# An encoder block with a mixture of experts on 8 cores: weights as float32 pieces, another order on PE, fewer bytes in the expert blocks

**Profiler page.** The page is one execution under the profiler, slowest core; times in us unless marked ns, Lnnn a source line. Parts: engine busy times, 40 slices in busy tenths (PEclk is TensorE's granted clock), DMA queues, the critical chain, the costliest instruction groups (busy, mean ns, idle before and its releaser), DMA issues.

```text
span 1777.7 us, 34603 instructions; the slowest of 8 cores (1708.9 to 1777.7 us)
## 1 busy us (share of the span) xinstructions
PE 1263.2 (71%) x9858; PEld 844.8 (48%) x9858; DVE 841.6 (47%) x1929; ACT 655.8 (37%) x1294; POOL 704.6 (40%) x1035
## 2 busy tenths in 40 slices
PE   2579988988889999889889874376878777770000
PEld 1356666666667666666666652133434334330000
DVE  2236555555555555555455544143444434332455
ACT  1336444544634544454453431142434334330000
POOL 4334443433433444344343324343444434414343
PEclk8689999999999999999999986698999989995555
DMA  9998689678887977976887692788979789958999
GB/s 199 181 159 125 108 114 125 89 102 128 95 127 102 114 116 93 132 90 102 119 93 91 81 102 65 220 271 274 310 249 337 255 279 304 305 184 283 308 323 337
DMA packets 86597, 315.15 MB, mean 177 GB/s; under 512 B 22125, under 2 KB 25582, under 8 KB 80512
## 3 DMA queue, kind: packets, MB, share of 16 engines
q0 software_dynamic: 43328, 167.47, 49.6%
q1 hardware_dynamic: 38480, 128.70, 30.6%
q10 hardware_dynamic: 4608, 16.78, 2.3%
HBM read 389.99 MB, written 143.16 MB: 300 GB/s over the span
## 4 chain that ended last, share of the span: by engine, by line
PE 47%; DMA 14%; issue 12%; DVE 11%; ACT 7%; another core or an unknown queue 6%; POOL 2%; DVEq 1%; ACTq 0%; POOLq 0%; SPq 0%
PE ps L418 8%; DMA arena<-y_scr,arena 7%; PE ps L586 6%; PE ps L605 6%; PE ps L442 5%; PE ps L339 3%; PE ps L407 3%; DMA arena<-web_scr,arena 3%; PE ps L328 3%; DMA arena<-w_in 3%; PE ps L432 2%; PE ps L367 2%; PE ps L429 2%; PE ps L308 2%
## 5 line engine op out<-in xcount | busy, mean ns | idle before, releaser
L418 PE MATMUL ps<-arena 128*128 128x256 bf16 x2048 | 266.3, 284 | 6.1 <-DVE arena L996 6.0
L418 PEld LDWEIGHTS ps<-arena 128*128 128x128 bf16 x2048 | 206.3, 102 | 44.6 <-issue 9.7
L586 PE MATMUL ps<-arena 128*128 128x512 bf16 x768 | 204.8, 413 | 16.0 <-DMA arena<-web_scr,arena 13.7
L1365 POOL TENSOR_TENSOR arena<-arena 128x256 bf16<-128x256 f32 x128 | 92.3, 725 | 306.1 <-DVE arena L996 289.1
L1463 POOL DMA_INDIRECT arena<-web_scr,arena x96 | 95.6, 996 | 235.7 <-PE ps L605 211.1
L605 PE MATMUL ps<-arena 128*128 128x512 bf16 x384 | 107.7, 406 | 84.7 <-ACT arena L852 74.5
L996 DVE SCALAR_TENSOR_TENSOR arena<-arena,ps 128x512 f32<-128x512 bf16 x128 | 87.6, 688 | 165.5 <-PE ps L432 158.5
L748 ACT ACTIVATE arena<-ps 128x512 bf16<-128x512 f32 x128 | 76.2, 596 | 235.8 <-PE ps L418 186.9
L1267 DVE SCALAR_TENSOR_TENSOR arena<-arena,ps 128x256 f32<-128x256 bf16 x96 | 40.5, 422 | 214.2 <-ACT arena L862 152.3
L586 PEld LDWEIGHTS ps<-arena 128*128 128x128 bf16 x768 | 80.5, 105 | 126.8 <-issue 50.6
L328 PE MATMUL ps<-arena 128*128 128x256 bf16 x1024 | 127.1, 278 | 15.3 <-DMA arena<-w_in 13.3
(11 more groups left out here) (204 smaller groups left out, 2451.4 us busy)
## 6 DMA issues: line engine op xcount, KB each, us to landing
web_scr<-we_l POOLq DMA_DIRECT2D x32, 1536.0 KB
y_scr<-arena SPq DMA_DIRECT2D x96, 512.0 KB
arena<-x SPq DMA_DIRECT2D x64, 512.0 KB, 6.1
out<-arena SPq DMA_DIRECT2D x32, 512.0 KB
arena<-out SPq DMA_DIRECT2D x32, 512.0 KB
out<-arena ACTq DMA_DIRECT2D x32, 512.0 KB
h_scr<-arena SPq DMA_DIRECT2D x32, 256.0 KB
arena<-w_in POOLq DMA_DIRECT2D x3, 2048.0 KB, 66.6
```

Of the source, the lines that this page charges most:

```text
L418: ins = e.matmul(pg[:, half * 256:(half + 1) * 256], lhsT=Win[:, k, base + m * 128:base + (m + 1) * 128], rhs=hT[s % 2][:, k, :], start=(k ...
L586: ins = e.matmul(psb[1 + t % 2][:, :], lhsT=XT[t % 3][:, k, :], rhs=Wge[w][:, k, :], start=(k == 0), stop=(k == 7))
L1365: e.tensor_tensor(out=mergedT[:, m, :], in0=m12[m % 2][:, 0:256], in1=m12[m % 2][:, 256:512], op=ALU.add).then_inc(sem["pool_merge"], 1)
```

**Starting point.**

| what | before |
|---|---|
| time, median of 3 (range) | 1768.29 us (1766.62 to 1794.38) |
| the profiled execution: its time, span of its slowest core | 1779.24 us, 1777.7 us |
| spans of the cores | 1708.9 to 1777.7 us |
| busy PE / DVE / ACT / POOL | 71% / 47% / 37% / 40% |
| first matmul group of the projections (L339) begins | 49.88 us |
| expert blocks | from about 1127 to 1600 us |
| final gathers and sums | from about 1600 us to the end |
| DMA by queues q0 (GpSimd, software) and q1 (hardware) | 167.47 MB and 128.70 MB |

**Computes.**

```python
def reference(x, ...):                       # x: (8, 4096, 1024)
    h = rmsnorm(x, norm1_g)
    proj = h @ w_in                          # width 4352
    q, k, v, cb, cc, cx, g_attn, g_conv = split(proj)      # 512,128,128,512,512,512,1024,1024
    q = partial_rope(rmsnorm(q, q_norm_g)); k = partial_rope(rmsnorm(k, k_norm_g))
    attn = windowed_gqa(q, k, v, attn_sink)  # |i-j| <= 128, 8 heads, 2 key heads
    conv = cb * (conv3(cc * cx, conv_w) + conv_b)
    merged = sigmoid(g_attn) * (attn @ w_attn_proj) + sigmoid(g_conv) * (conv @ w_conv_proj)
    x = x + merged @ w_out
    h2 = rmsnorm(x, norm2_g)
    # top 1 of 4 groups, then top 2 of its 8 experts (32 experts, hidden width 256)
    return x + hierarchical_moe(h2, ...)     # hid = silu(xb @ w_gate[e]) * (xb @ w_up[e]); hid @ w_down[e]
```

**Patch.**

1. `w_in`, `w_a`, `w_c` and `w_out` are loaded as 13 float32 pieces by the sync engine through hardware queues into three staging buffers (one is the later place of the residual tiles and others, one is Wout's, one that of Wa and Wc). ScalarE casts the first half of each piece's row groups to bfloat16, VectorE the second half; the gain of the first norm is multiplied in there. The normalisation of x then needs only the scalar.
2. The casts of expert weights start one iteration later.
3. On PE `q_transposes(n, 1)` moves behind the next branches and gates; on VectorE `q_norm(n, 1)` moves behind the last two convolution steps.
4. `hid_transposes(t - 1)` stands after four of the eight matmuls of `gate_up(t)`, not behind all eight.
5. The sixth chain of blocks (blocks 80 to 95) is stored by an indirect DMA of GpSimd, whose index puts rows of padding out of bounds; the rows of these blocks are filled with zeros by 16 stores in the first part's loop.
6. Of the 32 residual tiles of the last part, 10 are loaded at the end of the first part, 12 (instead of 22) during the blocks.
7. The first weights' gather is issued behind the gather of token numbers.

```diff
+        PIECES = [(w_in_piece(K0, CB0), 0), (w_in_piece(CC0, CX0), 1), (w_in_piece(CX0, GA0), 2), (w_in_piece(Q0, K0), 0),
+                  (w_in_piece(CB0, CC0), 1), (w_in_piece(GA0, GA0 + 512), 2), (w_in_piece(GC0, GC0 + 512), 0),
+                  (w_in_piece(GA0 + 512, GC0), 1), (w_in_piece(GC0 + 512, PW), 2),
+                  ((w_a.rearrange("(c p) n -> p c n", p=128), Wa, False), 0), ((w_c.rearrange("(c p) n -> p c n", p=128), Wc, False), 1),
+                  ((w_out[0:512, :].rearrange("(c p) n -> p c n", p=128), Wout[:, 0:4, :], False), 0),
+                  ((w_out[512:D, :].rearrange("(c p) n -> p c n", p=128), Wout[:, 4:8, :], False), 0)]
...
@@ block.tensor
                 branches(it, 0)
                 gates(it, 3)
-                q_transposes(n, 1)
                 branches(it, 1)
                 gates(it, 4)
+                q_transposes(n, 1)
...
                 for k in range(8):
+                    if k == 4 and t >= 1:
+                        hid_transposes(t - 1)
                     ins = e.matmul(psb[1 + t % 2][:, :], lhsT=XT[t % 3][:, k, :], rhs=Wge[w][:, k, :], start=(k == 0), stop=(k == 7))
...
                 gate_up(t)
-                if t >= 1:
-                    hid_transposes(t - 1)
                 token_transposes(t + 2)
...
@@ block.scalar
+            def weight_cast(n):
+
+                b, count, src = staged(n)
+                (_, dst, gain), half = PIECES[n][0], PIECES[n][0][1].shape[1] // 2
+                e.wait_ge(sem["dstg%d" % b], 16 * count)
+                if n == 0:
+                    e.wait_ge(sem["c_g1c"], 16)
+                if n >= 9:
+                    e.wait_ge(sem["dve_w"], 11 if n >= 11 else 9)
+                for k in range(half):
+                    ins = e.activation(out=dst[:, k, :], in_=src[:, k, :], func=AF.Copy, scale=g1c[:, k:k + 1] if gain else 1.0)
+                ins.then_inc(sem["act_w"], 1)
...
@@ block.vector
-                e.scalar_tensor_tensor(out=hb[r], in0=xt[r], scalar=rs1[r], in1=g1b, op0=ALU.mult, op1=ALU.mult).then_inc(sem["dve_h"], 1)
+                e.tensor_scalar(out=hb[r], in0=xt[r], scalar1=rs1[r], scalar2=None, op0=ALU.mult).then_inc(sem["dve_h"], 1)
...
                 conv(it, 1)
-                q_norm(n, 1)
                 conv(it, 2)
                 conv(it, 3)
+                q_norm(n, 1)
...
+            e.tensor_tensor(out=yrow, in0=w0[:, b0:NB], in1=wsk[:, b0:NB], op=ALU.add).then_inc(sem["dve_yrow"], 1)
...
@@ block.gpsimd
-                for ex in range(2 * s, 2 * s + 2):
+                if s == 0:
+                    return
+                if s == 1:
+                    e.wait_ge(sem["act_w"], NP)
+                for ex in range(2 * s - 2 + min(max(s - 2, 0), 2), 2 * s + min(max(s - 1, 0), 2)):
...
-            for c0, c1, nm in ((K0, CB0, "w_kv"), (CC0, GA0, "w_u"), (Q0, K0, "w_q"), (CB0, CC0, "w_cb"), (GA0, GC0, "w_g"), (GC0, PW, "w_g")):
-                e.dma_start(out=Win[:, :, c0:c1], in_=w_in[:, c0:c1].rearrange("(k p) n -> p k n", p=128)).then_inc(sem[nm], 16)
...
+            def results(t):
+
+                w, b = step_block(t)
+                if w < SCAT:
+                    return
+                e.wait_ge(sem["act_y"], t + 1)
+                e.wait_ge(sem["dve_y"], t + 1)
+                e.indirect_dma_start(out=y_d[:, :], out_offset=bass.IndirectOffsetOnAxis(ap=yrow[:, b - SCAT * CL:b - SCAT * CL + 1], axis=0),
+                                     in_=yb[t % YR], in_offset=None, bounds_check=last_y, oob_is_err=False).then_inc(sem["dyp%d" % (t % YR)], 16)
...
@@ block.sync
+            def piece(n):
+                b, count, dst = staged(n)
+                if count >= 2:
+                    m = max(m for m in range(n) if PIECES[m][1] == b)
+                    e.wait_ge(sem["act_w"], m + 1)
+                    e.wait_ge(sem["dve_w"], m + 1)
+                e.dma_start(out=dst, in_=PIECES[n][0][0]).then_inc(sem["dstg%d" % b], 16)
...
+                if it == NS:
+                    e.wait_ge(sem["pool_merge"], 8 * NS)
+                    for i in range(X2E):
+                        e.dma_start(out=x2p[i], in_=out[i * 128:(i + 1) * 128, :]).then_inc(sem["dx2p"], 16)
...
+                for b in range(SCAT * CL + it - 1, NB, NS) if it >= 1 else ():
+                    e.dma_start(out=y_d[b * 128:(b + 1) * 128, :], in_=zrows_d).then_inc(sem["zy"], 16)
...
-                e.dma_start(out=y_d[b * 128:(b + 1) * 128, :], in_=yb[t % YR]).then_inc(sem["dys%d" % (t % YR)], 16)
-                if t % 4 == 0 and t // 4 < X2N:
-                    e.dma_start(out=x2p[t // 4], in_=out[t // 4 * 128:(t // 4 + 1) * 128, :]).then_inc(sem["dx2p"], 16)
+                if w < SCAT:
+                    e.dma_start(out=y_d[b * 128:(b + 1) * 128, :], in_=yb[t % YR]).then_inc(sem["dys%d" % (t % YR)], 16)
+                i = X2E + t // 6
+                if t % 6 == 5 and i < X2N:
+                    e.dma_start(out=x2p[i], in_=out[i * 128:(i + 1) * 128, :]).then_inc(sem["dx2p"], 16)
```

More of the change, by code:

```diff
@@ L251, in build_nc @@
         ab = [rflat[:, r * 4096:(r + 1) * 4096].bitcast(F32).rearrange("p (c d) -> p c d", c=2) for r in range(CR)]
-        x2p = [M.alloc(D, F32) for _ in range(X2N)] + [wflat[:, r * 2048:(r + 1) * 2048].bitcast(F32) for r in range(NT - X2N)]
+        x2b = []
+        for _ in range(X2N):
+            x2b.append((M.off >= in_use_until_last_router, M.alloc(D, F32)))
+        x2p = [a for free, a in x2b if free] + [a for free, a in x2b if not free] + [wflat[:, r * 2048:(r + 1) * 2048].bitcast(F32) for r in range(NT - X2N)]
+        assert sum(free for free, a in x2b) >= X2E
         tg = [M.alloc(256) for _ in range(2)]
@@ L262, in step_block, with y_stored, w_in_piece, staged @@
             return t % NCH, (t % NCH) * CL + t // NCH
+        def y_stored(t):
+            mine = [u for u in range(t % YR, t + 1, YR) if (step_block(u)[0] < SCAT) == (step_block(t)[0] < SCAT)]
+            return sem["%s%d" % ("dys" if step_block(t)[0] < SCAT else "dyp", t % YR)], 16 * len(mine)
+        def w_in_piece(c0, c1):
+            return w_in[:, c0:c1].rearrange("(k p) n -> p k n", p=128), Win[:, :, c0:c1], True
+        PIECES = [(w_in_piece(K0, CB0), 0), (w_in_piece(CC0, CX0), 1), (w_in_piece(CX0, GA0), 2), (w_in_piece(Q0, K0), 0),
[4 more added lines that the diff above has]
+                  ((w_out[512:D, :].rearrange("(c p) n -> p c n", p=128), Wout[:, 4:8, :], False), 0)]
+        NP = len(PIECES)
+        P_KV, P_U, P_Q, P_CB, P_G0, P_G1, P_AC = 1, 3, 4, 5, 7, 9, 11
+        def staged(n):
+            b = PIECES[n][1]
+            (src, dst, gain), rows = PIECES[n][0], PIECES[n][0][1].shape[1]
+            cols = dst.shape[2]
+            return b, sum(1 for m in range(n + 1) if PIECES[m][1] == b), stage[b][:, 0:rows * cols].rearrange("p (k n) -> p k n", k=rows)
         F_of = {}
@@ L781, in _ @@
                 x_square(it + 2, 0)
+                if it == 0:
+                    weight_cast(4)
                 v_copy(n)
+                if it == -1:
+                    weight_cast(1)
+                    weight_cast(2)
+                if it == 0:
+                    weight_cast(5)
                 exps(i0, 0)
@@ L790, in _ @@
                 exps(i0, 5)
+                if it == -1:
+                    weight_cast(3)
+                if it == 0:
+                    weight_cast(6)
                 cc_copy(n, 0)
@@ L880, in step, with weight_cast @@
                 e.wait_ge(sem["dve_step"], steps[0])
+            def weight_cast(n):
+                b, count, src = staged(n)
+                (_, dst, gain), rows = PIECES[n][0], PIECES[n][0][1].shape[1]
+                e.wait_ge(sem["dstg%d" % b], 16 * count)
+                if n >= 9:
+                    e.wait_ge(sem["act_w"], 11 if n >= 11 else 9)
+                for k in range(rows // 2, rows):
+                    if gain:
+                        ins = e.tensor_scalar(out=dst[:, k, :], in0=src[:, k, :], scalar1=g1c[:, k:k + 1], scalar2=None, op0=ALU.mult)
+                    else:
+                        ins = e.tensor_copy(out=dst[:, k, :], in_=src[:, k, :])
+                ins.then_inc(sem["dve_w"], 1)
             def h_norm(s, j):
@@ L1159, in _ @@
                 h_norm(it + 2, 1)
+                if it == -2:
+                    weight_cast(0)
+                if it == 0:
+                    weight_cast(8)
                 conv(it, 0)
@@ L1364, in merge @@
                     e.wait_ge(sem["pe_wo"], 4 * s)
+                if s == 0 and m == 0:
+                    e.wait_ge(sem["const_dve"], 2)
                 e.tensor_tensor(out=mergedT[:, m, :], in0=m12[m % 2][:, 0:256], in1=m12[m % 2][:, 256:512], op=ALU.add).then_inc(sem["pool_merge"], 1)
@@ L1486, in _ @@
                                  in_offset=bass.IndirectOffsetOnAxis(ap=row_i[:, 0:1], axis=0), bounds_check=NE * 32 - 1, oob_is_err=False).then_inc(sem["dtokg"], 16)
+            e.wait_ge(sem["dve_widx"], 1)
+            weights(0)
```

(19 more changed lines are left out.)

148 lines of the change are left out of this document (101 added, 47 removed).

**Predicted.** The prediction took weight waits to bound the start, PE's convolution wait the loop, and DMA and hidden-row copy waits, close together, the blocks. Sum: 1768 - 30 (start) - 5 (loop) - 50 (blocks) = 1683 us, range 1640 to 1732.

**Outcome.** The edit cost 3.4% of the run time.

| | before | after |
|---|---|---|
| median | 1781.34 us (4 runs, 1766.62 to 1797.79) | 1824.89 us (4 runs, 1821.33 to 1836.34) |
| ratio, 95% interval | | 1.0336 (1.0259 to 1.0414) |
| spans of the profiled execution's cores | 1708.9 to 1777.7 us | 1734.5 to 1834.8 us |

The change made the kernel slower by 3.4%.

A forecast was written before the change was run, and what follows sets the result against it.

The forecast's parts named there:

- Start: Kernel start, waiting for weights: uncast pieces through hardware queues let projections begin near 20 us; 30 us saved, not 45.
- strongest risk: Casts hold ScalarE and VectorE, start gains nothing, blocks gain 20 us, loop 5 us longer: about 1753 us; within 2%: 0.12.
- Loop: Main loop: PE loses 35.0 us to the convolution; reordering and cheaper normalisation, against 16 added zero stores, save 5 us.
- Order of convolution and q, cheaper normalisation, zero stores: Main loop: convolution before q's second pass and cheaper first normalisation, against 16 zero stores of 0.5 MB; 5 us saved.
- Blocks: Expert blocks: most of the 74.5 us hidden-row copy wait goes and bytes shrink; the gains overlap, 50 us saved.
- the 49 us worked out from bytes: Expert blocks: scatters skipping padding and 10 moved residual loads remove 13.6 MB, 49 us at 277 GB/s.
- Transition: Between loop and blocks: takes 10 residual loads (5.2 MB) where DMA is only 40% busy; no cost counted.
- Final sums: Final combination, 98 us of it at 96% DMA and 327 GB/s: moves the same bytes and stays.

**Why the prediction was wrong.**

The forecast was 1683 us, faster by 5%; the kernel takes 1824.89 us and is slower by 3.4% (2.6 to 4.1), an outcome that had been given a chance of 0.03. The main cause is the staged float32 weights together with the schedule of expert casts that makes room for them: with these taken back the ratio to the kernel before was 0.9989 (0.9883 to 1.0095, from two executions; the other eight were slower and left out), with them 1.0336 (1.0259 to 1.0414), and 1.0424 (1.0128 to 1.072) when repeated. Of the two the staging weighs more: with the old schedule put back beside it the ratio was still 1.0401 (1.0205 to 1.0597), while the new schedule alone, in the kernel before, cost 24 us or 1.4% in two executions.

- **Start: 30 us saved were forecast, 21 were lost.** The step was that the projections wait 46 us for the first casting load and would begin near 20 us with plain ones. It failed in two ways. It misread a link of the chain as the first weights: the projection at 49.88 us in the kernel before (L339, called the first one in the table ahead of the prediction) is that of q. The keys and values (L308) were projected from 22.15 us already and u (L328) from 39.01; PE's waits for weights were 13.3 us before u, 1.5 before q and 12.0 before the first branches, 27 us in all on the slowest core. And plain loads do not bring weights sooner: their 312 GB/s are float32, the casting loads' 187 GB/s are bfloat16, which is 65 weights per ns against 72. So keys and values came at 19.40 us and u at 38.39, hardly earlier. Then the rotation of the keys waited until 49 us (q came at 57.03 us, 7 us later than before) for small constants whose one semaphore is completed by a load queued behind weight pieces 3 and 4, and the three buffers came free only where casts stood in the engines' fixed order, which left DMA idle from 60 to 80 us (busy for 0.06 of the time on one core, 0.19 on another). Constants first gave back 6 us, casts earlier 8, both 14. The other 7 us are the landing of the 2 MB pieces, 18.6 and 21.7 us for two of them in that kernel, which fits the doubled bytes; this last part is read from its chain and not isolated. The prediction named the casts in the engines' order as its strongest risk, but priced it at no gain where it was a loss.
- **Loop: 5 us saved were forecast, 48 were lost (36.6 in iterations 2 and 3, 11.8 elsewhere).** The step that failed was an omission: the expert casts' new schedule, none in iteration 0 and three in each of iterations 2 and 3, had no term. Iterations 2 and 3 took 160 us for the mean core instead of 123. With the same schedule alone in the kernel before they took 151 us, 162 to 173 on five cores, PE being busy for 16.75 of 60 us on one of them. Two casts per iteration from the first on brought them back to 127 us, and a catch-up at the end to 132. Neither made a kernel that is clearly faster than the changed one (ratios 1.0401 and 1.034 to the kernel before), for the same transfers then stood elsewhere: in the start, whose first residual went to 196 us, or in the last iterations, of which one interval rose from 55 to 72 us. The reading behind it was at hand: DMA was busy for 0.80 of the time from 360 to 1000 us before the change, and by an estimate from packets (a cast is 3 of 32 KB on each DMA engine, 4.60 us each) three casts take 41 us of each engine in an iteration of about 60 us, which with the other transfers is a share of 1.06: a third cast had no room.
- **Order of convolution and q, cheaper normalisation, zero stores:** a gain of 5 us was counted, mostly for the wait ahead of the convolution's projection. That wait did not move: 34.7 us before and 33.8 after in the mean over the eight cores. The normalisation's instruction on VectorE did become cheaper, 0.75 us instead of 1.28. With staging and the cheaper normalisation undone, and the new order and the zero stores kept, the loop of cores 4 to 7 was 937 us against 923, in one execution of each. So the new order gained nothing there; whether it or the zero stores cost the 14 us was not tried.
- **Blocks: 50 us were forecast, 33 came.** The mechanism was right and its size was off, for it was read from one core. The wait for the copy of the hidden rows was 74.5 us on core 1, whose page was read, but 24 to 75 and 44.5 us in the mean over the eight cores; it fell to 9.5. The wait for expert weights stayed, at 31.8 us before and 34.4 after, in spite of fewer bytes, and so the 49 us worked out from bytes did not come on top. How much of the 33 us is chance stays open, for in the kernel before with another schedule of casts the same blocks took 407.7 us instead of 418.7.
- **Transition: not counted, 7 us lost.** Ten residual loads were moved there as free. GpSimd's wait for the last scatter of token numbers, which the first gather needs, rose from 4.2 to 16.3 us in the mean over the cores; with staging undone and these loads kept it was 11.6 us, and the transition 41.4 us instead of 46.6 (39.2 before). So the loads are the likely cause of that wait, but by themselves of little of the 7 us; they were not taken out alone.
- **Final sums: no change forecast, 1 us measured.**

**What to carry to other kernels.**

Before work is moved out of one stage, look at what the receiving iterations have left of the shared resource, here the DMA engines' busy share, and give the moved transfers a term of their own. A semaphore shared by several loads is complete only with the last of them, so a faster first load is worth nothing if a constant for the same step is queued behind bulk pieces. A wait that is to be removed should be read on all cores: the core that ended last may have the largest. A rate in GB/s counts written bytes, so a casting load and a plain one are compared by elements.

**What the runs showed of the hardware.**

- A casting DMA from HBM to HBM was cut into packets of 32 KB that took 4.1 to 4.9 us each (medians of five stretches) beside 0.16 to 0.17 us for the 4 KB packets of plain transfers, and a 512 KB load of x beside three such casts took 47.6 us to land, against 7.7 us. Beside the casts one 4 KB packet started for each packet of 32 KB, 128 of either from 290 to 330 us.
- Casting loads of weights wrote 3.58 MB of bfloat16 in 25 us (45 to 70 us of the kernel before, where all transfers made 187 GB/s at a DMA share of 1.08), plain ones 5.18 MB of float32 in 20 us (40 to 60 us of the changed one, 312 GB/s at 0.98): 72 weights per ns against 65.
- The same packed schedule lengthened two iterations together by 35 to 50 us on five cores of the kernel before and left three as they were, in one execution.
